# Attention of the two dilated mixers by even and odd tokens, in pairs of two heads

**Trace summary.** The page is one execution under the profiler, slowest core; times in us unless marked ns, Lnnn a source line. Parts: engine busy times, 40 slices in busy tenths (PEclk is TensorE's granted clock), DMA queues, the critical chain, the costliest instruction groups (busy, mean ns, idle before and its releaser), DMA issues.

```text
span 2038.2 us, 28922 instructions
## 1 busy us (share of the span) xinstructions
PE 2009.3 (99%) x11661; PEld 1730.9 (85%) x11661; DVE 1437.0 (71%) x1824; ACT 1017.1 (50%) x1282; POOL 37.0 (2%) x78
## 2 busy tenths in 40 slices
PE   7999999999999999999999999999999899999998
PEld 7788788999888878888899998887888798998887
DVE  5887788778787677767887876555645579756554
ACT  4444544544644464445455446445644657646443
POOL 0000000000000000000000000000000000000000
PEclk9999999999999999999999999999999999999999
DMA  9787698649687758758865676554755444566552
GB/s 327 255 281 246 205 300 255 158 153 315 198 282 248 258 180 292 244 193 276 288 191 165 221 255 224 189 185 149 223 186 187 151 141 133 185 202 200 186 186 83
DMA packets 355929, 438.04 MB, mean 215 GB/s; under 512 B 9571, under 2 KB 323371, under 8 KB 355796
## 3 DMA queue, kind: packets, MB, share of 16 engines
q1 hardware_dynamic: 350592, 420.51, 63.2%
q0 software_dynamic: 4160, 14.23, 3.2%
q10 hardware_dynamic: 1044, 1.46, 0.2%
HBM read 435.05 MB, written 1.11 MB: 214 GB/s over the span
## 4 chain that ended last, share of the span: by engine, by line
PE 93%; DVE 2%; ACT 2%; DVEq 1%; DMA 1%; issue 0%; SPq 0%; ACTq 0%
PE PC L1869 7%; PE PC L1871 7%; PE PA L1869 7%; PE PC L1870 7%; PE PA L1871 7%; PE PA L1870 7%; PE PB L1869 6%; PE PB L1871 6%; PE PB L1870 6%; PE PA L1862 5%; PE PA L1863 4%; PE PA L1864 4%; PE PC L1900 3%; PE PC L1862 2%; PE PC L1864 2%; PE PC L1863 2%
## 5 line engine op out<-in xcount | busy, mean ns | idle before, releaser
L1228 DVE TENSOR_TENSOR lo<-raw,hi 128x2048 fp32r<-128x2048 f32 x274 | 626.6, 2288 | 216.3 <-ACT hi L733 215.4
L733 ACT ACTIVATE hi<-raw 128x2048 fp32r<-128x2048 f32 x277 | 529.5, 1912 | 252.5 <-PE PC L1871 109.1
L1254 DVE SCALAR_TENSOR_TENSOR acc<-raw,cs,acc 128x256 f32<-128x256 f32 x448 | 217.0, 484 | 34.9 <-issue 1.3
L1869 PE MATMUL PA<-hi,nn 128*128 128x512 f32 (+1 forms) x528 | 209.7, 397 | 6.7 <-DVE nn L1336 5.6
L1862 PE MATMUL PA<-nn,hi 128*128 128x256 f32 x720 | 209.0, 290 | 2.2 <-ACT q L1130 1.3
L1871 PE MATMUL PA<-hi,nn 128*128 128x512 f32 (+1 forms) x528 | 205.2, 389 | 0.0
L1870 PE MATMUL PA<-lo,nn 128*128 128x512 f32 (+1 forms) x528 | 204.9, 388 | 0.0
L1863 PE MATMUL PA<-nn,lo 128*128 128x256 f32 x720 | 203.6, 283 | 0.0
L1864 PE MATMUL PA<-nn,hi 128*128 128x256 f32 x720 | 203.4, 282 | 0.0
L1869 PE MATMUL PB<-hi,nn 128*128 128x512 f32 x400 | 157.4, 394 | 0.5 <-DVE nn L1336 0.5
L1871 PE MATMUL PB<-hi,nn 128*128 128x512 f32 x400 | 155.9, 390 | 0.0
(11 more groups left out here) (326 smaller groups left out, 3970.4 us busy)
## 6 DMA issues: line engine op xcount, KB each, us to landing
raw<-in_w_in SPq DMA_DIRECT2D x90, 1024.0 KB, 5.9
raw<-in_ada_w SPq DMA_DIRECT2D x66, 1024.0 KB, 6.5
raw<-in_ffn_w_gate SPq DMA_DIRECT2D x88, 512.0 KB, 4.1
raw<-in_ffn_w_up SPq DMA_DIRECT2D x88, 512.0 KB, 5.7
raw<-in_ffn_w_down SPq DMA_DIRECT2D x44, 1024.0 KB, 5.2
raw<-in_ffn_w SPq DMA_DIRECT2D x88, 512.0 KB, 4.8
raw<-in_ffn_w SPq DMA_DIRECT2D x22, 1024.0 KB, 4.8
raw<-in_w_o SPq DMA_DIRECT2D x12, 1024.0 KB, 6.8
```

Of the source, the lines that this page charges most:

```text
L733: A(paired(n, parts_of(n)[0]), raw_of(n), ACT.Copy).then_inc(hi_done, 1)
L1228: V.tensor_tensor(paired(n, l), raw_of(n), paired(n, h.bitcast(F32)), ALU.subtract).then_inc(lo_done, 1)
L1254: i = V.scalar_tensor_tensor(o, w[:, k, :], cs[:, k:k + 1], o, ALU.mult, ALU.add)
L1869: MM(o, xl, wh[:, c0:c0 + w], start=first, stop=False, skip_group_check=True)
```

**Old kernel.**

| what | value |
|---|---|
| time, median of 3 runs | 2039.67 us (2039.53 to 2041.19) |
| span of the profiled execution | 2038.2 us |
| PE busy | 2009.3 us (99%) |
| PE weight loads busy | 1730.9 us (85%) |
| DVE busy | 1437.0 us (71%) |
| ACT busy | 1017.1 us (50%) |
| POOL busy | 37.0 us (2%) |
| chain that ended last | PE 93%, DVE 2%, ACT 2% |

**Task.**

```python
DILATION_GROUPS = ((128, 1), (512, 4), (2048, 16))   # window, dilation
...
logits = jnp.einsum("bnqrhe,bnkrhe->bnrhqk", qb, kb) * (HEAD_DIM ** -0.5)
logits = jnp.where(mask, logits + bias, NEG_INF)
...
alpha = jax.nn.softmax(jnp.stack(lses, axis=0), axis=0)
o = jnp.sum(alpha[..., None] * jnp.stack(outs, axis=0), axis=0)
y_attn = o.reshape(B, S, ATTN_OUT) @ w_attn_out
...
y_conv = (cb * _causal_dwconv(cc * ch, conv_w)) @ w_conv_out   # 3 taps
merged = jax.nn.sigmoid(g_conv) * y_conv + jax.nn.sigmoid(g_attn) * y_attn
```

**Patch.** The tokens are kept in the order even, odd from the load of `x` on, so a tile of 128 is all even or all odd tokens. A step is now a pair of two heads of one parity: for each head two blocks of group 0 (own and other parity) and one block each of groups 1 and 2, 8 blocks in all for each of 8 pairs a layer. The logits of the two heads alternate between the lower and the upper 64 rows. The logits have two buffers (`S1`), the turned weights one (`pT1`). Turns and value products stand later among the half units. The convolution reads both parities from `cpad`, and its first two taps move to the end of a chunk. The swapping of the head order in the splits goes. Before the second block's attention its values are brought back to natural order through HBM, the norm before it writes its output in natural order, and `x` is brought back the same way.

```diff
-            act.dma_start(x[:, :, :], a["x"].rearrange("b (t p) d -> (b p) t d", p=P)).then_inc(x_in, 16)
+            act.dma_start(x[:, :, :], a["x"].rearrange("b (p e) d -> (b p) e d", e=2)).then_inc(x_in, 16)
...
+BLOCKS = (((1, 0), (0, 0), (2, 0), (0, 1)), ((0, 0), (1, 1), (0, 1), (2, 1)))
...
-            def logits_pair(st0, s):
-                for e, g in ((0, 0), (0, 2), (0, 1), (1, 0), (1, 2), (1, 1)):
-                    qt, qc, p0, kt, kc, _ = parts(1, s + e)[g]
-                    c0 = 896 - g * 256 if e else g * 256
-                    i = MM(SC[:, c0:c0 + P], qt[p0:p0 + HD, qc, 0:P], kt[p0:p0 + HD, kc, 0:P], ...
+            def pair_logits(l, n):
+                c, e = divmod(n, 2)
+                if n:
+                    pe.wait_ge(sc_free, (l * PAIRS + n) * 2)
+                own = slice(e * P, (e + 1) * P)
+                for g in range(3):
+                    for i in range(2):
+                        r, o = slice(i * HD, (i + 1) * HD), SC[:, i * 4 * P:(i + 1) * 4 * P]
+                        q = q1[r, 4 * g + c, own]
+                        if g == 0:
+                            m = MM(o.rearrange("p (b z k) -> p b z k", b=2, z=2)[:, :, 1 - e, :], q,
+                                   k1[r, c, :].rearrange("p (b k) -> p b k", b=2), ...
+                        else:
+                            z = (2 * g - 2 + e) * P
+                            m = MM(o[:, z:z + P], q, k1[r, 4 * g + c, own], ...
+            def pair_turn(l, n):
+                pe.wait_ge(nm_done, l * PAIRS + n + 1)
+                if n:
+                    pe.wait_ge(pt_done, l * PAIRS + n)
+                for b in range(8):
+                    for e in range(2):
+                        r = slice(e * HD, (e + 1) * HD)
+                        m = nc.tensor.transpose(PT1[:, b, e], S1[r, n % 2, b * P:(b + 1) * P], ident[r, r])
+            def pair_attend(l, n):
+                c, e = divmod(n, 2)
+                pe.wait_ge(pt_done, l * PAIRS + n + 1)
+                if e == 0 and c:
+                    pe.wait_ge(ol_done, l * 4 + c)
+                for j, (g, kb) in enumerate(BLOCKS[e]):
+                    for i in range(2):
+                        v0 = g * 512 + (2 * c + i) * HD
+                        m = MM(OB[i * HD:(i + 1) * HD, e * P:(e + 1) * P], v1[:, kb, v0:v0 + HD],
+                               pT1[:, (4 * i + j) * P:(4 * i + j + 1) * P], ...
...  (PE, the chunk)
                         arrive(c + u)
+                        if u == 2:
+                            pair_logits(l, 2 * j + 1)
                         half(c + u, prod[u], 0, nh, nl)
+                        if u == 2:
+                            pair_turn(l, 2 * j)
+                            if j:
+                                pair_attend(l, 2 * j - 1)
                         if u == 0:
-                            if j:
-                                turn_weights(1, st0, 4 * j - 1)
-                            logits_pair(st0, 4 * j)
-                        elif u == 1:
-                            turn_weights(1, st0, 4 * j)
-                            logits(1, st0, 4 * j + 2)
-                        else:
-                            attend1(st0, l, 2 * j)
-                            turn_weights(1, st0, 4 * j + 2)
+                            pair_logits(l, 2 * j)
                         half(c + u, prod[u], 1, nh, nl).then_inc(unit_done, 1)
-                        if u == 0:
-                            if j:
-                                attend1(st0, l, 2 * j - 1)
-                        elif u == 1:
-                            turn_weights(1, st0, 4 * j + 1)
-                            logits(1, st0, 4 * j + 3)
+                        if u == 0 and j:
+                            pair_turn(l, 2 * j - 1)
+                            pair_attend(l, 2 * j - 2)
...  (PE, the tail: unit 0 holds pair_turn 7 and pair_attend 6, unit 1 pair_attend 7; before, unit 0 held turn 15 and attend 7)
...  (DVE, the chunk)
-                    logits(1, st0, 4 * j, l * 4)
+                    pair_logits(l, 2 * j)
                     if j:
-                        conv(j - 1, (0, 1))
-                    normalise(1, st0, 4 * j)
+                        conv(j - 1, (2,))
+                    pair_normalise(l, 2 * j)
+                    if j:
+                        conv_low(j - 1)
+                    split(c + 3)
+                    pair_logits(l, 2 * j + 1)
+                    split(c + 4)
+                    pair_normalise(l, 2 * j + 1)
                     if j:
                         chunk_low(l * 4 + j - 1, j - 1, oH1, oL1)
-                    logits(1, st0, 4 * j + 1, l * 4)
-                    if j:
-                        conv(j - 1, (2,))
-                    normalise(1, st0, 4 * j + 1)
-                    if j:
-                        conv_low(j - 1)
-                    logits(1, st0, 4 * j + 2, l * 4)
-                    split(c + 3)
-                    normalise(1, st0, 4 * j + 2)
-                    logits(1, st0, 4 * j + 3, l * 4)
-                    split(c + 4)
-                    normalise(1, st0, 4 * j + 3)
                     after(c + 2)
...
+                    conv(j, (0, 1))
                     split(c + 5)
...  (POOL, before and in the second block)
+                    gp.dma_start(scr_v.rearrange("(p e) f -> p e f", e=2), m322[:, :].rearrange("p (e f) -> p e f", e=2))
+                    gp.dma_start(v2[:, :, :], scr_v.rearrange("(t p) f -> p t f", t=2)).then_inc(v2_in, 16)
...
+            gp.dma_start(scr_x.rearrange("(p e) d -> p e d", e=2), x[:, :, :]).then_inc(rows_out, 16)
+            gp.dma_start(x[:, :, :], scr_x.rearrange("(t p) d -> p t d", t=2)).then_inc(rows_in, 16)
```

More of the change, by code:

```diff
@@ L124, with width @@
 SLOT, PREV, RAW_FULL = slot_tables()
[L127 to L143, removed]
+BLOCKS = (((1, 0), (0, 0), (2, 0), (0, 1)), ((0, 0), (1, 1), (0, 1), (2, 1)))
+def width(s):
+    return (1 + s % 2) * P
 def chunk_of(hu):
@@ L262, in build @@
         f3 = sb("f3", [P, 512])
-        cpad = sb("cpad", [P, 2, T + 4])
+        cpad = sb("cpad", [P, 2, T + 8])
         oH1 = sb("oH1", [P, 4, T], F32R)
-        with ExitStack() as r:
-            oL1 = sb("oL1", [P, 4, T], F32R, r)
-        pT_more = sb("pT_more", [P, 4 * T])
+        oL1 = sb("oL1", [P, 4, T], F32R)
         ident = sb("ident", [P, P])
@@ L292, in build @@
         with ExitStack() as r:
+            B1 = sb("B1", [P, 2, 5 * P], F32, r)
+            pT1 = sb("pT1", [P, 8 * P], F32, r)
+            S1 = sb("S1", [P, 2, 8 * P], F32, r)
+        with ExitStack() as r:
             w3 = sb("w3", [P, 2, 2048], F32R, r)
@@ L507, in build, with parts @@
         BANK1, BANK2 = tail_banks(TAIL1, True), tail_banks(TAIL2, False)
[L511 to L516, removed]
+        def parts(s):
             hp = s // 2
@@ L732, in split @@
                     act.wait_ge(unit_done, finished(PREV[n]))
-                A(paired(n, parts_of(n)[0]), raw_of(n), ACT.Copy).then_inc(hi_done, 1)
+                A(parts_of(n)[0], raw_of(n), ACT.Copy).then_inc(hi_done, 1)
             def after(n):
@@ L803, in high @@
                     act.wait_ge(ua_done if who == "act" else ud_done, count)
-                    A(nh[:, 2 * j:2 * j + 2, t * P:(t + 1) * P], ub[:, 2 * j:2 * j + 2, :], ACT.Copy)\
+                    A(in_order(nh[:, 2 * j:2 * j + 2, :], Aq, t), ub[:, 2 * j:2 * j + 2, :], ACT.Copy)\
                         .then_inc(nh_done, 1)
@@ L924, in ffn, with weights_out @@
                 hidden_tile(NG - 1, 1)
-            def weights_out(blk, st0, s):
-                nb = len(parts(blk, s)) * width(blk, s) // P
-                act.wait_ge(t_done, st0 + s + 1)
+            def weights_out(s):
+                nb = 2 * width(s) // P
+                act.wait_ge(t_done, AT2 + s + 1)
                 if s >= 2:
[L931 to L938, removed]
-                else:
-                    A(weights_t(s, 0, nb), PT[:, 0:nb * P], ACT.Copy).then_inc(pt_done, 1)
@@ L942, in exps @@
[L942 to L952, removed]
+                    act.wait_ge(av_done, 16 + s - 1)
@@ new lines, in weights_out, with exps, pair_weights_out @@
+                A(weights_t(s, 0, nb), PT[:, 0:nb * P], ACT.Copy).then_inc(pt_done, 1)
+            def exps(s):
+                act.wait_ge(lg_done, AT2 + s + 1)
+                for e in range(2):
+                    i = A(logits2(s)[:, e, :], logits2(s)[:, e, :], ACT.Exp,
+                          bias=negm[:, s % 4, e:e + 1], accum_out=ssum[:, s % 4, e:e + 1])
+                i.then_inc(ex_done, 1)
+            def pair_weights_out(l, n):
+                act.wait_ge(t_done, l * PAIRS + n + 1)
+                if n:
+                    act.wait_ge(av_done, l * PAIRS + n)
+                A(pT1[:, :].rearrange("p (b e q) -> p b e q", b=8, e=2), PT1, ACT.Copy).then_inc(pt_done, 1)
@@ L954, in chunk_high, with pair_exps @@
+            def pair_exps(l, n):
```

(139 more changed lines are left out.)

242 lines of the change are left out of this document (110 added, 132 removed).

**Outcome.** Slower: a run takes 2.6% more time than it did.

The changed kernel takes 2094.74 us (median of 4 runs, 2086.62 to 2097.12) against 2040.43 us for the kernel before in the same comparison: a ratio of 1.0257, 95% interval 1.0238 to 1.0277. It is 2.6% slower; 2029 us were forecast.

A forecast was written before the change was run, and what follows sets the result against it. PE was taken to bound the kernel where the change acts; 1.8 us a chunk over eight chunks gave 14 us, less 3 us for losses, so 2029 us was predicted, 8 in 10 between 2022 and 2036 us.

The forecast's parts named there:

- The step of the prediction that failed: First mixer's chunks: PE, busy all 42 us, sets the pace, so PE time removed comes off the end nearly in full.
- The rival that I named: Chunks: DVE's longer in-order list delays each turn about 3 us, 24 us in all, about 2050 us; slower had chance 0.07.
- 14 us gross and 11 us net: Eight chunks: 14 us of PE time saved, 11 us after 3 us taken off for losses.
- 1.8 were summed up: Per chunk: logits 0.9 us, turns and value products 0.5 us, switches 0.4 us less, together 1.8 us.
- alternating rows overlapping: A chunk's logits: products in different rows overlap throughout, 1.0 us a pair, 2.0 us instead of 2.9, 0.9 us less.
- where 0.5 were forecast: Turns and value products: blocks fall from 18 to 16 a chunk, four turns and four product instructions fewer, 0.5 us less.
- four switches at 0.1 us: Attention on PE: six groups a chunk instead of ten, about 0.1 us for each switch, 0.4 us less.
- The 3 us taken off for small waits: Deduction for a shorter way after the last value product, strided reads and second-mixer waits behind the values' HBM trip: 3 us.

**Why the prediction was wrong.**

**The main cause: where the new bias lines lie in HBM.** The change keeps five bias lines a head, 8192 bytes apart. All 128 partitions read 512-byte windows of the same five lines, and a load of 320 KB took a median of 14.4 us, against 7.1 us for 384 KB in the old layout with three lines 12288 bytes apart. Part of the 14.4 us is that the loads are now asked for in pairs, so that the second waits for the first (of one pair, the first landed after 10.8 us and the second after 18.3). With the lines of a head put next to one another, 1024 bytes apart, and nothing else changed, pairs included, a load landed in 4.9 us and the changed kernel took 2036.99 us instead of 2094.74: 58 us, the whole loss and a little more. The opposite edit on the old kernel, from 12288 to 16384 bytes between lines, took it from 2041.29 to 2051.22 us, and a load from 7.1 to 8.9 us. The Trainium skill ("DMA: Bandwidth & Descriptors", Latency and other measured facts, the entry on HBM row pitch at large powers of two) reports, for copies between HBM tensors, half the rate with rows 4 MiB apart of that with rows 512 KiB apart, and names channel aliasing as an unverified inference. The loads here are others, with pieces 8 and 16 KiB apart and all partitions on the same few lines; they are slow too, and no run shows the mechanism inside the HBM. The runs also do not tell a distance that is a power of two from one that is merely long: 1024 bytes, the fast layout, is a power of two as well. It was not mainly the number of runs (stretches of consecutive bytes), my first theory: 768 runs of 512 bytes in the old kernel instead of 384 of 1024, asked for in two halves that landed in 6.5 us each, cost 5 us.

**How it reached PE.** In three ways. DVE waited 55.4 us in twelve places for a bias, and behind it PE waited 23.8 us for room for the next logits, six times some 4 us. The slow loads held the DMA engines at 45 GB/s, so weights came late at each mixer's start, which cost 12.7 us of PE. A wait of 5.9 us in the tail, for the low part of the last attention output, went with the rest when the lines were moved, and so did 2.2 us of waits for normalised weights. Together these are 44.6 us. The two mixers took 59.0 us more than with the lines moved (331.35 + 331.15 against 301.58 + 301.90). Most of the other 14 us is PE at 1.2 GHz behind each gap: its busy time was 2019.4 us against 2006.6, with the same 11597 instructions.

**The step of the prediction that failed** is that PE, busy for all of 42 us in the chunks before, would go on setting the pace, so that PE time taken out would come off the end "nearly in full, as long as the longer delays keep the softmax ahead of the turns". The softmax did not stay ahead: it waited for its bias, and PE's idle time rose from 28.9 to 74.6 us. I counted what the engines do and not what they wait for from outside. The bias loads were in the diff, from three lines to five, in shorter runs, with a new pitch and asked for in pairs after the second use, and they had no term in the sum and no place among the risks. The rival that I named, DVE running its list of convolution taps and weight splits ahead of the softmax, gave PE 24 us of waits, and PE did wait 23.8 us for DVE; that is chance. DVE had not too much to do, it stood and waited for the loads.

**PE's saving was there.** With the lines moved, the two mixers took 301.58 and 301.90 us against 306.71 and 307.01 before, 10.2 us less; 14 us gross and 11 us net were forecast. A chunk went from 24.72 us (between two requests for the same head's buffer, 377.29 and 402.01) to 23.48 us (between two pairs' logits, 361.75 and 385.23): 1.24 us less, where 1.8 were summed up. The trace of PE with the lines moved (start us, length us, what, count) and that of the kernel before split this:

```profile
361.75 0.70 PE L2103 MATMUL PC<-k,q 64*128 64x256 f32 x4
...
362.83 0.38 PE L1876 MATMUL PA<-nn,hi 128*128 128x256 f32 x1
...
365.89 0.71 PE L2118 MATMUL PB<-ident,S 64*128 64x64 f32 x16
366.53 1.09 PE L2130 MATMUL PC<-pT,v 128*64 128x128 f32 x16
367.55 0.39 PE L1876 MATMUL PA<-nn,hi 128*128 128x256 f32 x1
```

From start to start, a pair's logits take 1.08 us, 2.16 us a chunk, against 2.84 us before (1.01, 0.82 and 1.01): 0.7 us less, where 0.9 were forecast from alternating rows overlapping. Turns and value products take 3.33 us a chunk against 3.68: 0.35 us less, where 0.5 were forecast. And PE leaves the weight units four times a chunk instead of five, at about 0.2 us each time (the starts on either side of such a stretch lie 0.21 and 0.22 us apart instead of 0.12): 0.2 us less, where four switches at 0.1 us were forecast. So every term was right in its sign and too large in its size. The 3 us taken off for small waits, in the tail above all, were not needed: with the lines moved no wait remains in the tail.

**A second, smaller loss was not foreseen at all.** The feed-forwards got 7.0 us longer in sum although no instruction of theirs changed. The longer padding of the convolution moved the fourth weight buffer by 32 bytes and left the activations of the feed-forwards, with which it is multiplied, in their place; these matmuls of 128x512 took 395 ns instead of 389. Put back to its old address, with the bias in one run a partition, they had their old length and all six feed-forwards theirs within 0.3 us (three of them 190.01, 190.04 and 188.56 us, against 190.05, 190.02 and 188.55). It is not the buffer's own alignment alone: against operands that had moved by the same 32 bytes its matmuls stayed at 390 ns, and they took 395 when it alone was put back. The best kernel here, with the bias in one run a partition and 32 bytes of padding, took 2032.42 us, 0.43% under the kernel before. That lies in the range forecast for the change, but only with two repairs that the forecast did not know of. What the mixers lose or gain by the addresses of their other buffers stays open.

**What to carry to other kernels.**

Go through every DMA of a change as through its instructions: bytes, the distance between the pieces in HBM, when it is asked for, when it is needed, and which weight loads run beside it. Small tables that all partitions read are best kept close together in HBM; if a load of few bytes keeps the DMA engines busy at a low rate, move its source before anything else. And when stages that a change does not touch grow by the same small share, compare the addresses of their buffers, those of both operands of a matmul.

**What the runs showed of the hardware that was not expected.**

- The same 640 runs of 512 bytes landed in 14.4 us with lines 8192 bytes apart and in 4.9 us with lines 1024 bytes apart; the DMA engines were about as busy (0.98 and 0.94 of a window of 4 us), at 45 and 310 GB/s with the weight loads beside them.
- Runs of 512 bytes and one run of 2560 bytes a partition landed alike, in 4.9 and 5.0 us.
- A weight buffer moved by 32 bytes, against operands that stayed, made fp32r matmuls of 512 columns 6 ns longer (389 to 395); against operands that moved with it nothing changed (390). Moved by 64 bytes (to 175040), two of the three passes still took 393 to 395 ns.
- A gap of 6 us on PE cost more than itself: the granted clock was 0.50 behind it, and matmuls started 0.22 us apart instead of 0.12.
- An fp32 operand that DVE reads from SBUF with a step of five elements made an instruction of 128x512 take 1.095 us instead of 0.684 us.
